# Two thirds of a modulation product moved from the first mixer's TensorE to the second mixer's VectorE

## The diff under test

In `mixer1` only pieces 0 to 3 of `w_ada` (`sh1`, `sc1`) stay. The total is formed after level 2, its row part and the transfer of the rows to DRAM are gone, and the attention half of `merge` stands between levels 6, 7 and 8 and ahead of the recurrence's output. In `mixer2` the eight other pieces come through ring slot 0, one at a time but for the second, which uses slot 1; the 26 weight pieces use slots 1 to 3 after the first turn. VectorE multiplies each of a piece's eight row blocks (128 x 512) by the column of silu(c) and adds it to a running sum that starts as the bias row; TensorE sums four such sums over the partitions with a product by ones (`ada_total`), ScalarE takes the four rows and sends them to DRAM. Four pieces are read in the forget phase, four in the value phase.

```diff
@@ mixer1
-        NP_ = 6 * D // BANK
+        NP_ = 2 * D // BANK
...
             project(18, early)
             level(1)
             project(18, late)
-            mod_piece(4)
             level(2)
+            mod_total()
             project(19)
             level(3)
-            mod_piece(5)
             project(20, early)
             level(4)
             project(20, late)
-            mod_piece(6)
             level(5)
             weighted_values()
-            mod_piece(7)
             level(6)
-            mod_piece(8)
-            mod_piece(9)
+            for half in range(2):
+                pe.wait_ge(*has_come(WO + half))
+            pe.wait_ge(s_pvtk, 2)
+            merge(0, 0, range(4, 8))
             level(7)
-            mod_piece(10)
-            mod_piece(11)
+            merge(1, 0, range(4, 8))
             level(8)
-            mod_total()
+            pe.wait_ge(s_modc, 1)
+            merge(0, 1, range(4, 8))
+            merge(1, 1, range(4, 8))
             pe.wait_ge(s_Atk, NLV + 1)
...
-            for half in range(2):
-                pe.wait_ge(*has_come(WO + half))
-            pe.wait_ge(s_pvtk, 2)
-            merge(0, 0, range(4, 8))
-            merge(1, 0, range(4, 8))
-            pe.wait_ge(s_modc, 2)
-            merge(0, 1, range(4, 8))
-            merge(1, 1, range(4, 8))
...
@@ mod_total
-                pe.matmul(ps[0:KD, 7, :], pick[:, KD:3 * KD:2], mpart[:], start=True, stop=False)
-                pe.matmul(ps[0:KD, 7, :], c.ident[0:KD, 0:KD], brow2[:], start=False, stop=True).then_inc(s_msum, 1)
...
@@ m2_load and the pieces
+            [("w_ada_2", a) for a in (3 * D, 3 * D + 512, 4 * D, 4 * D + 512, 2 * D, 2 * D + 512, 5 * D, 5 * D + 512)]
+ADA2 = 26
+M2_SLOTS = ((0, ADA2, ADA2 + 2, ADA2 + 3, ADA2 + 4, ADA2 + 5, ADA2 + 6, ADA2 + 7, 24), (1, ADA2 + 1, 6, 9, 12, 15, 18, 21, 25),
+            (2, 4, 7, 10, 13, 16, 19, 22), (3, 5, 8, 11, 14, 17, 20, 23))
+M2_AT = {p: 4 * turn + slot for slot, ps in enumerate(M2_SLOTS) for turn, p in enumerate(ps)}
+M2_BEFORE = {p: ps[turn] for ps in M2_SLOTS for turn, p in enumerate(ps[1:])}
+M2_ISSUE = (ADA2, ADA2 + 1, ADA2 + 2, 4, ADA2 + 3, 5, 6, 7, ADA2 + 4, 8, 9, 10, 11, 12, 13, 14, ADA2 + 5, 15, ADA2 + 6, 16, ADA2 + 7, 17,
+            18, 24, 19, 20, 21, 22, 23, 25)
...
@@ mixer2, SP
-            for p in range(4, len(M2_PIECES)):
-                sp.wait_ge(*used(p - 4))
+            for p in M2_ISSUE:
+                sp.wait_ge(*used(M2_BEFORE[p]))
                 m2_load(c, sp, t, p)
...
@@ mixer2, PE
+            def ada_total(b, bank):
+                pe.wait_ge(s_ada, 4 * b + 4)
+                for i in range(4):
+                    mm = pe.matmul(ps[32 * i:32 * i + 32, bank, :].rearrange("p (a n) -> p a n", a=2), c.ones[:, 0:32], ada_sum[4 * b + i],
+                                   start=True, stop=True)
+                mm.then_inc(s_as, 1)
+
...
             tokens(0)
+            pe.wait_ge(s_ptk, 16)
+            ada_total(0, 7)
...
             mm.then_inc(s_cols, 1)
+            ada_total(1, 5)
             values(6)
             values(7)
...
@@ mixer2, DVE
+            def ada(i, ks=range(KD)):
+                w = arrived(dve, ADA2 + i)
+                if ks[0] == 0:
+                    dve.wait_ge(s_cs, 1)
+                    dve.wait_ge(s_ab, 16 if i < 4 else 48)
+                for k in ks:
+                    ins = dve.scalar_tensor_tensor(ada_sum[i], w[:, k, :].rearrange("p (a n) -> p a n", a=2), csilu[:, k:k + 1], ada_sum[i],
+                                                   ALU.mult, ALU.add)
+                    if k < KD - 1:
+                        link(ins)
+                if ks[-1] == KD - 1:
+                    ins.then_inc(s_ada, 1)
+
+            ADA_AT = {1: (1, range(0, 3)), 2: (1, range(3, 6)), 3: (1, range(6, 8)), 4: (2, range(0, 3)), 5: (2, range(3, 6)), 6: (2, range(6, 8)),
+                      9: (3, range(0, 3)), 10: (3, range(3, 6)), 11: (3, range(6, 8))}
+            ada(0)
             for j in range(HH):
                 forget(j)
+                if j in ADA_AT:
+                    ada(*ADA_AT[j])
...
             dve.wait_ge(s_o, 4)
+            ada(4)
             values(0)
+            ada(5)
             values(1)
             for j in range(4, 8):
                 conv(j)
-            for j in range(2, 6):
-                values(j)
+            values(2)
+            ada(6)
+            values(3)
+            values(4)
+            ada(7)
+            values(5)
```

More of the change, by code:

```diff
@@ L223, in mixer1 @@
         each = sb("mod_each", [2 * KD, 4, 4, 2])
-        brow2 = sb("mod_later_bias", [KD, BANK])
         mask_f = sb("mask_f", [P, 7, P], U8)
-        mrow = sb("mod_rows", [KD, BANK])
         flat = lambda x: x[:].rearrange("p a n -> p (a n)")
@@ L250, in mixer1 @@
         s_mpart, s_mptk, s_msum, s_modc = (sem("mod_" + x) for x in ("part", "part_taken", "sum", "cols"))
-        s_mout = sem("mod_out")
         w_cols = [1552, 2064, 0, 1024, 512, 2576]
@@ L261, in mixer1 @@
         ADA, WO, NX = 6, 6 + NP_, 8 + NP_
-        read_order = [0, 1, ADA, 2, ADA + 1, 3, ADA + 2, ADA + 3, 4, ADA + 4, ADA + 5, 5] + [ADA + i for i in range(6, NP_)]
+        read_order = [0, 1, ADA, 2, ADA + 1, 3, ADA + 2, ADA + 3, 4, 5]
         label = {}
@@ L322, in _ @@
             pool.dma_start(brow[:], t["b_ada_2"][:, 0:2 * D].rearrange("o (k p) -> (o k) p", p=P)).then_inc(s_mb, 16)
-            pool.dma_start(brow2[:], t["b_ada_2"][:, 2 * D:6 * D].rearrange("o (i n) -> (o i) n", n=BANK)).then_inc(s_mb, 16)
             pool.dma_start(gn[:], row_view(t["gla_norm_g"], 0, GDV)).then_inc(s_gn, 16)
@@ L433, in mod_piece @@
                     pe.wait_ge(s_pick, 1)
-                    pe.wait_ge(s_mb, 32)
+                    pe.wait_ge(s_mb, 16)
                     pe.matmul(ps[:, 6, 0:4 * KD], brow[:], each[:].rearrange("k q i r -> k (q i r)"), start=True, stop=False, skip_group_check=True)
@@ L448, in mod_total, with merge @@
                 last.then_inc(s_msum, 1)
-                pe.matmul(ps[0:KD, 7, :], pick[:, KD:3 * KD:2], mpart[:], start=True, stop=False)
-                pe.matmul(ps[0:KD, 7, :], c.ident[0:KD, 0:KD], brow2[:], start=False, stop=True).then_inc(s_msum, 1)
+            def merge(tt, half, ks):
+                for k in ks:
+                    last = pe.matmul(ps[:, 4 + 2 * half + tt, :], nT[:, k, tt * P:(tt + 1) * P], piece(c, slots[WO + half])[:, k, :],
+                                     start=(k == 4), stop=(k == 3))
+                return last
             early, late = range(0, 4), range(4, KD)
@@ L600, in _ @@
             level(2)
+            act.wait_ge(s_mpart, NP_)
+            act.activation(mpart[:], ps[:, 7, :], ACT.Copy).then_inc(s_mptk, 1)
             take(18)
+            act.wait_ge(s_msum, 1)
+            for r in range(2):
+                ins = act.activation(c.modc[:, r, :].rearrange("p (i q) -> p q i", q=4),
+                                     ps[:, 6, 0:4 * KD].rearrange("p (q i r) -> p q i r", q=4, r=2)[:, :, :, r], ACT.Copy)
+            ins.then_inc(s_modc, 1)
             level(3)
@@ L612, in _ @@
             level(8)
[L613 to L622, removed]
             for tt in range(TT):
@@ L625, in _ @@
                 act.activation(catG[:, :, tt * P:(tt + 1) * P], ps[:, 2 + tt, :].rearrange("p (k n) -> p k n", k=4), ACT.Copy).then_inc(s_cT, 1)
-            act.wait_ge(s_mout, 16)
         @block.vector
@@ L1801, in m2_load @@
     name, a = M2_PIECES[p]
-    load_cols(c, sp, c.s_m2, p % 4, t[name], a)
+    load_cols(c, sp, c.s_m2, M2_AT[p] % 4, t[name], a)
 M2_PIECES = [("w_in_2", a) for a in (O_HQ, O_HQ + 512, O_HF, O_HF + 512, O_HF + 1024, O_HF + 1536, O_HV, O_HV + 512, O_HG, O_HG + 512,
                                      O_MQ, O_MQ + 512, O_MV, O_MV + 512, O_MG, O_MG + 512, O_P11, O_P12, O_P11 + 512, O_P12 + 512)] + \
-            [(w, a) for w in ("w_branch_a_2", "w_branch_b_2", "w_out_2") for a in (0, 512)]
+            [(w, a) for w in ("w_branch_a_2", "w_branch_b_2", "w_out_2") for a in (0, 512)] + \
+            [("w_ada_2", a) for a in (3 * D, 3 * D + 512, 4 * D, 4 * D + 512, 2 * D, 2 * D + 512, 5 * D, 5 * D + 512)]
[6 more added lines that the diff above has]
+            18, 24, 19, 20, 21, 22, 23, 25)
 def mixer2(c, t, mod):
@@ L1860, in mixer2 @@
         den = sb("den_", [P, 1])
+        cvec, csilu = c.modc[:, 1, 0:KD], c.modc[:, 1, KD:2 * KD]
+        ada_sum = [AT[:, 2 * i:2 * i + 2, 1:3, :].rearrange("p a q n -> p a (q n)") for i in range(4)] + \
+                  [y_m[:, i // 2, (i % 2) * 512:(i % 2) * 512 + 512].rearrange("p (a n) -> p a n", a=2) for i in range(4)]
+        ada_rows = (misc[:, D:D + 512], FT[:, 0:512])
         pre = s4.rearrange("p (x a n) -> p x a n", x=2, a=KD)
@@ L1889, in mixer2 @@
         s_es, s_eg = sem("expert_scale_in"), sem("expert_gain")
+        s_ada, s_cin, s_cs, s_az2, s_ab, s_as, s_atk, s_arow = (sem("ada_" + a) for a in (
```

(41 more changed lines are left out.)

## The computation

```python
def modulation(cvec, w_ada, b_ada):
    m = jax.nn.silu(cvec) @ w_ada + b_ada
    return jnp.split(m, 6, axis=-1)
...
def second_block(x, c, ctx, c_ctx, w_ada, b_ada, ...):
        sh1, sc1, g1, sh2, sc2, g2 = [m[:, None, :] for m in modulation(c, w_ada[l], b_ada[l])]
        csh1, csc1, cg1, csh2, csc2, cg2 = modulation(c_ctx, w_ada[l], b_ada[l])
        h_lat = rms_norm(x, norm1_g[l]) * (1.0 + sc1) + sh1
        h_ctx = rms_norm(ctx, norm1_g[l]) * (1.0 + csc1) + csh1
        mix_lat, mix_ctx = token_mixer(h_lat, h_ctx, ...)
        x = x + g1 * mix_lat
        h2 = rms_norm(x, norm2_g[l]) * (1.0 + sc2) + sh2
        x = x + g2 * hier_moe_2(h2, ...)
```

## Baseline

| | before |
|---|---|
| time, median of 3 (lowest to highest) | 1652.03 us (1648.03 to 1653.16) |
| profiled execution, span | 1653.4 us |
| mean granted TensorE clock | 0.917 of full speed |
| busy PE / DVE / ACT / POOL | 1382.2 / 651.0 / 242.8 / 69.9 us (84 / 39 / 15 / 4%) |
| HBM read | 525.69 MB, 319 GB/s over the span |
| DVE busy tenths, the eight slices from 744 to 1075 us | 2 5 8 6 6 3 2 4 |
| `w_ada_2` pieces, from issue to landing | 2048 KB each, median 9.2 us, 12 of them |
| `w_in_2` and `w_in` pieces, from issue to landing | 2048 KB each, median 8.5 us, 26 of them |

### One profiled run, no edit

One profiled execution on the slowest core, in us unless ns is written; L12 is line 12 of the kernel. 1 busy time (PEld: TensorE's weight loads), 2 busy tenths in 40 slices (PEclk: granted clock), 3 DMA queues, 4 the chain that ended last, 5 costly groups with the idle time before them and its releaser, 6 DMA issues. The chain is left out here.

```text
span 1653.4 us, 27783 instructions
## 1 busy us (share of the span) xinstructions
PE 1382.2 (84%) x12010; PEld 904.6 (55%) x12010; DVE 651.0 (39%) x1783; ACT 242.8 (15%) x498; POOL 69.9 (4%) x109
## 2 busy tenths in 40 slices
PE   7999798998788879679999999999796666576666
PEld 6645455665465556368766846888353333333333
DVE  4624456212132334222586632433264323332234
ACT  2321322100011112032221212221100000000000
POOL 2400100000000000030000100010000000000000
PEclk9999899999898889889999999999988888878788
DMA  9989689999999999984233342432999999999996
GB/s 336 259 301 384 232 350 408 420 416 421 416 413 420 415 415 417 410 288 153 103 115 115 110 150 72 140 119 115 388 390 428 429 428 428 428 429 429 429 413 257
DMA packets 104281, 528.54 MB, mean 320 GB/s; under 512 B 10248, under 2 KB 28944, under 8 KB 78048
## 3 DMA queue, kind: packets, MB, share of 16 engines
q1 hardware_dynamic: 99360, 522.50, 78.7%
q0 software_dynamic: 2304, 4.12, 1.2%
q10 hardware_dynamic: 2496, 0.15, 0.1%
HBM read 525.69 MB, written 1.06 MB: 319 GB/s over the span
## 5 line engine op out<-in xcount | busy, mean ns | idle before, releaser
L1445 PE MATMUL ps<-weight_ring,e_xT 128*32 128x256 f32 x3456 | 252.5, 456 | 157.6 <-DMA weight_ring<-in_w_up_dram 90.1
L1445 PEld LDWEIGHTS ps<-weight_ring,e_xT 128*32 128x32 f32 x3456 | 139.2, 130 | 266.2 <-issue 218.6
L1730 DVE TENSOR_TENSOR e_g<-e_act_g,ps 128x128 f32<-128x128 f32 x64 | 24.9, 389 | 267.6 <-ACT e_act_g L1534 266.4
L1534 ACT ACTIVATE e_act_g<-ps 128x128 f32<-128x128 f32 x64 | 17.7, 277 | 616.4 <-PE ps L1445 616.4
L1728 DVE TENSOR_TENSOR e_act_g<-e_act_g,ps 128x128 f32<-128x128 f32 x32 | 9.2, 287 | 230.0 <-ACT e_act_g L1534 229.9
L1472 PE MATMUL ps<-weight_ring,e_gT 128*32 128x256 f32 x1568 | 94.8, 382 | 3.2 <-DVE e_gT L1734 2.0
L1445 PE MATMUL ps<-expert_set,e_xT 128*32 128x256 f32 x640 | 56.8, 532 | 48.3 <-DMA expert_set<-in_w_up_dram 48.3
L2205 PE MATMUL ps<-expert_set,weight_ring 128*128 128x256 f32 x384 | 84.5, 380 | 0.0
L2205 PEld LDWEIGHTS ps<-expert_set,weight_ring 128*128 128x128 f32 x384 | 73.4, 191 | 10.1
L1413 PE MATMUL ps<-e_y,e_GwT 32*128 32x256 f32 x1024 | 73.7, 402 | 2.1 <-DVE e_y L1762 1.5
L1405 PE MATMUL ps<-e_n,e_Gt 128*32 128x256 f32 x1056 | 73.4, 396 | 0.8 <-DVE e_Gt L1653 0.7
(11 more groups left out here) (562 smaller groups left out, 1868.8 us busy)
## 6 DMA issues: line engine op xcount, KB each, us to landing
weight_ring<-in_expert_w_dram SPq DMA_DIRECT2D x89, 2048.0 KB, 20.3
weight_ring<-in_w_in_dram SPq DMA_DIRECT2D x26, 2048.0 KB, 8.5
weight_ring<-in_w_gate_dram SPq DMA_DIRECT2D x19, 2048.0 KB, 33.5
weight_ring<-in_w_up_dram SPq DMA_DIRECT2D x19, 2048.0 KB, 38.0
weight_ring<-in_w_down_dram SPq DMA_DIRECT2D x18, 2048.0 KB, 39.2
weight_ring<-in_w_ada_dram SPq DMA_DIRECT2D x12, 2048.0 KB, 9.2
expert_set<-in_w_gate_dram SPq DMA_DIRECT2D x10, 2048.0 KB, 32.7
expert_set<-in_w_up_dram SPq DMA_DIRECT2D x10, 2048.0 KB, 37.2
```

What stands on the lines that cost most here:

```text
L1445: mm = pe.matmul(ps[32 * j:32 * j + 32, 4, 0:256].rearrange("p (w f) -> p w f", w=2), xT[:, k, :], w13[:, :, k, j * P:(j + 1) * P], start= ...
L1534: act.activation(act_g[:], ps[:, 4, 0:P], gated).then_inc(s_silu, 1)
L1730: dve.tensor_tensor(g[:], spread(act_g[:]), spread(ps[:, 4, P:2 * P]), ALU.mult).then_inc(s_g, 1)
```

## On the chip

Run time went up by 0.66%.

The kernel after takes 1661.63 us, median of 4 runs (1660.71 to 1664.86). The kernel before, run beside it, takes 1650.28 us, median of 4 (1648.03 to 1653.16). The ratio is 1.0066, with a 95% interval of 1.0048 to 1.0085. The ratios are those on record with their intervals; they differ by up to 0.0008 from the quotients of the medians.

What follows compares the result with a forecast made beforehand. The prediction took TensorE to bound both mixers where the change acts, with VectorE mostly idle. It summed 6 us less in the first mixer and 5 to 6 us more in the second to likeliest 1650.5 us, range 1643 to 1658.

Steps and rivals of the forecast that it cites:

- 6 us of gain in the first mixer: First mixer: last output half starts some 8.4 us earlier, a cold restart takes back some 2 us; experts start 6 us earlier.
- 5 to 6 us of loss in the second: Second mixer: TensorE's stall in the value phase, the two totals and a late forget piece cost 5 to 6 us.
- 4 us of stall: Value phase, second mixer: eighth piece ends at about 994 us, TensorE wants the second total at 990.2, so it waits 4 us.
- two totals of 0.9: Second mixer: TensorE gets two totals of the modulation sums, 0.9 us each, reckoned as half a piece.
- 0.5 for a late piece: Forget phase, second mixer: a piece that lands late costs about 0.5 us, though VectorE has room there.
- the fifth of the eight moved pieces: Value phase, second mixer: VectorE is free from 942.0 us, so the fifth piece ends at 948 us.
- its round: Value phase, second mixer: each piece through one slot needs 9.2 us to land and 6 us of VectorE steps plus links.
- The way to slower that the prediction named: Slot 0: queued pieces land later still, in the forget phase too; second mixer loses 12 us, 1658 us; slower overall 0.20.
- TensorE's idle time ahead of the transposes: First mixer: with the attention half moved ahead, TensorE idles 8.6 us while VectorE normalises after the recurrence's output.
- the last half of the output product: First mixer: it starts at about 157 us instead of 165.7, some 8.4 us earlier.
- The cold restart: First mixer, after TensorE's idle stretch: transposes at about twice their usual time take back some 2 us.
- a mere move: First mixer: the attention half, 13.9 us, only moves ahead of the recurrence's output, which then ends at about 148.1 us.

Runs made afterwards that it cites:

- the larger sets of the kernel before: The kernel before, unchanged, run again in two later sets beside the experiments: 1652.08 us (24 runs) and 1652.42 us (19 runs).

## Looking back

### Why the prediction was wrong

**The main cause.** The change costs time because TensorE waits 13.3 us in the second mixer for the second total of the modulation sums, which stands in its program ahead of the last two value products. With the total moved behind these two products, and nothing else changed, the kernel took 1649.05 us, 0.9990 of the kernel before (0.9975 to 1.0004), where the changed kernel takes 1.0066 (1.0048 to 1.0085): the whole loss is gone. A gain is not shown, since that interval holds 1.

**The direction.** The forecast was about equal, 1650.5 us in a range of 1643 to 1658, with 0.20 for a slowdown by over 0.3%. Measured were 1661.63 us. The sum had 6 us of gain in the first mixer and 5 to 6 us of loss in the second; in the profiles it was 7.5 us at the end of the first mixer, 9.5 us by the first token product, and 15 us of loss in the value phase. The sum has a slip of its own: its terms for the second mixer (4 us of stall, two totals of 0.9, 0.5 for a late piece) add up to 6.3, and 6 us less with 5 to 6 more give 1651 to 1652 us from 1652.03, not 1650.5. This slip did not decide the outcome.

**The step that failed.** The forecast let the fifth of the eight moved pieces start as soon as VectorE was free, at 942.0 us, and so had it end at 948 and the eighth at about 994, while TensorE wanted the second total at 990.2: a stall of 4 us. The mechanism was right, one slot with a load and a sum in turn, and its round nearly so: forecast 15.2 us (9.2 + 6), measured 15.7 on the mean of three (941.44 to 988.55). What was missed is the start. In the kernel after everything up to here runs 8.3 us earlier, so the fifth sum should have begun at 933.7 us; it began at 941.44. Of these 7.7 us, 5.6 are VectorE's wait for bias rows from which the sum starts: GpSimd loads them only after its own wait for VectorE's normalised output, behind another load and a zeroing of 1.82 us. The other 2.1 us are four small copies of VectorE just before, which took 3.13 us instead of 1.01 beside that zeroing. The prediction read VectorE's row and the weights' landing time, not the third input of the sum. With the bias rows loaded ahead of that wait, and nothing else changed, the stall was 7.3 us and the kernel 1.0027 of the kernel before (1.0012 to 1.0041). The start was late by 7.7 us and three rounds were longer by 1.5 us in all, which is the 9 us by which the stall was under-estimated. A smaller term was mis-sized too: the second total took 1.94 us behind the stall, forecast 0.9.

**What was luck.** The eighth sum ended at 994.8 us, close to the forecast 994, but only because the kernel after runs 8.3 us earlier up to there. And the three rounds took 14.7, 17.2 and 15.3 us: the middle one was set by VectorE's four convolutions, which stand ahead of the seventh sum, and not by the load that the forecast counted. The way to slower that the prediction named, pieces in the one slot landing later still, did not occur: 8.4 and 9.0 us from issue to sum, against the 9.2 that it took.

**The rest of the stall is the single slot.** With the sixth piece sent through another slot the stall was 5.9 us and the time 1.0011 of the kernel before (0.9996 to 1.0025). The two repairs overlap: together they left 4.1 us, at 0.9993 (0.9979 to 1.0007), since the seventh sum then stands behind VectorE's convolutions, in program order, and the eighth load behind that sum.

**What held.** In the first mixer, TensorE's idle time ahead of the transposes was forecast as 8.6 us and measured as 7.7 (6.76 and 0.94); the last half of the output product was forecast to start at about 157 us and started at 156.4. The cold restart was forecast as 2 us: that half took 15.80 us instead of 14.00. What the forecast did not count is that the recurrence's output ran faster, 2.84 us instead of 4.57, at a granted clock of 1.00 instead of 0.60. In the forget phase VectorE's four sums cost TensorE nothing: its products took 55.42 us before and after, and the late piece forecast with 0.5 us did not occur. The first total took 1.06 us, forecast 0.9.

**What the second part of the change was worth.** The attention half of the output product between the last levels was treated as a mere move, with the idle time it opens booked as a cost. With the half put back to its old place the kernel took 1659.63 us, 1.0044 of the kernel before (1.0032 to 1.0056), and the stretch that the move touches was 1.5 us shorter (46.7 against 48.2 us). Between the levels the half fills 5.6 us of gaps (2.67, 2.07 and 0.86) and spares the slow recurrence product behind them (5.49 us against 2.84), but it opens 7.7 us of gap, with slow transposes and a product longer by 1.8 us behind it.

**What stays open.** The profiles differ by 6.7 us and the medians by 11.4 us in the first set of runs, or 9.2 to 9.6 us against the larger sets of the kernel before. Most of this comes from which execution was profiled: with the 1.7 us between span and time, the profiled execution of the kernel before took about 1655.1 us (an estimate from its span of 1653.4), 3 to 5 us above its medians, and that of the kernel after 1661.83, 0.2 above its own. Single executions of the kernel before spread over 9 us (1647.27 to 1656.25); which stage spreads was not tried.

### What to carry to other kernels

When work moves to an idle engine, write down every input of its first step, and for each the wait that stands ahead of it in the queue that brings it; here VectorE stood still for 5.6 us for two rows of 4 KB. A chain of load and use through one buffer costs the sum of both each turn, so ask where its end is waited for, and put that wait as late in the program of the busy engine as its own consumers allow: one moved line brought TensorE's next stages forward by 12 us, where the two repairs of the chain took 6.0 and 7.3 us off the wait. Look at the consumers too: 2.3 us of the wait came back because ScalarE takes the total ahead of work that the next stage needs. Filling a gap on the busy engine with work that covered another gap is worth only the difference of the two, less the slower restart; here it cost 1.5 us.

### What the runs showed of the hardware that was not expected

A copy on VectorE was held up by GpSimd. The four small copies that VectorE makes ahead of the fifth sum (4 x 128 values each) take 3.13 us after the change and 1.01 us before; the third of them took 2.39 us where the median is 0.21, from 933.17 to 935.56 us, while GpSimd zeroed 128 x 2048 values (from 933.66 us, 1.82 us long). With that zeroing moved to another time they took 0.99 us. The Trainium skill (SBUF — State Buffer, "SBUF: two separate sides") states that VectorE's operations in a two-port mode, which it names a float32 copy within SBUF to trigger, and GpSimd share a pair of ports as an exclusive lock, and that the loser blocks for the whole instruction; the rows agree in that the copy ended 0.1 us after the zeroing. That by the profile it had begun 0.5 us before the zeroing, and was held all the same, they do not explain.

The granted clock follows TensorE's gaps. In the stretch from 150 to 175 us the core's windows (span of the window, busy time of PE, PEld, DVE, ACT and POOL, granted clock, DMA share, GB/s) are, before and after (after the change TensorE stands still in the last 2.8 us of it as well, its first mixer done):

```profile
150.00:175.00 25.00, 24.75 (x70) 11.79 (x69) 8.04 (x13) 1.08 (x2) 1.68 (x1) 1.00 0.73 309
```

```profile
150.00:175.00 25.00, 17.83 (x40) 8.26 (x40) 7.43 (x11) 1.87 (x3) 1.88 (x3) 0.80 0.00 1
```

After the change four transposes take 1.12 us behind the gap of 6.76 us (granted clock 0.50 from 153.4 to 156.4 us), and eight take 1.04 us in the run with the attention half put back, where no gap is ahead of them (1.00 from 154.3 to 155.4 us): the lower of the two levels, 1.2 GHz, against 2.4. Behind the stall of 13.27 us the total takes 1.94 us at 0.50, and 1.07 us at 1.00 where it runs behind value products without a stall.
